# A causal convolution of 31 taps on TensorE: 32 time phases in place of 16, and the phase-to-partition move by VectorE transposes in place of DMAs

## The chip, the cores and the metric

The kernel runs on the 8 cores of one Trainium2 chip. Each core holds one half (4096 positions) of one of four sequences and computes both layers for it. Cores don't talk to each other. The time of a run is the device time of the slowest core in microseconds (us); the times of several runs are given by their median.

## The reference

Two mixer layers with residuals over `x` of shape (4, 8192, 1024), with 16 meta tokens ahead of each sequence. Layer A is a gated convolution of 3 taps, layer B a Conformer convolution of 31 taps. Only layer B is touched here:

```python
def causal_dwconv(u, w, b):      # out[t, c] = b[c] + sum_k w[k, c] * u[t - (K-1) + k, c]
    ...
def mixer_conformer_conv(h, w_in, conv_w, conv_b, ln_g, ln_b, w_out):
    proj = jnp.einsum("btd,de->bte", h, w_in)                 # (B, T, 3*D_INNER)
    ua, ub, z = jnp.split(proj, 3, axis=-1)
    u = ua * jax.nn.sigmoid(ub)                                # GLU
    v = jax.nn.silu(layernorm(causal_dwconv(u, conv_w, conv_b), ln_g, ln_b))
    return jnp.einsum("bte,ed->btd", jax.nn.silu(z) * v, w_out)
# K_CONF = 31, D_MODEL = 1024, D_INNER = 2048; then h = h + y, and a last RMSNorm
```

## The kernel before

The program has no scheduler. Each engine's program (`pe_program`, `act_program`, `dve_program`, `pool_program`, `sp_program`) is an order written out by hand, and semaphores tie them together. An instruction that waits holds up all behind it on its engine.

**Stages.** Layer A's projections (L353, to 931 us), its output projection with the transposes into `HN` (L372, L385, to 1178 us), then layer B: for each of 16 blocks `j` of 128 channels (`JC` = 16) a *step* of 9 tiles `t`. Each tile is one `proj_ab` (L402): 8 matmuls for the gate half and 8 for the value half, 460 positions wide. ScalarE's `gate` (L594) takes the gate half, and VectorE's `glu` (L798) writes `U`. After `proj_ab(j, t)` come one or more blocks `conv(j - 1, g2)` (L420) for the channel block before. From 1709 us on the z projection (L440) runs, with the last convolution blocks between, and then the output projection (L480).

**The buffers of the projection.** `proj_ab` has two pairs of PSUM banks. Unit `u = 9 * j + t` waits for `s_u >= u - 1`, so for the `glu` of unit `u - 2`. This is the place at which VectorE can hold up TensorE.

**The convolution.** Time is cut into `PH` = 16 phases: position `t = 16 q + p`. `U[channel][p][q]` holds the GLU output, 128 channels on the partitions. For the convolution a partition must hold one phase of one of 8 channels, so `UR[(p, c8)][g][q]` is filled by 16 DMAs for each `j` (`move_u`, L1170, on SyncE's queue), each of 128 pieces of 516 bytes. A group `g` (16 of them) is then 3 matmuls (shifts `d` = 0, 1, 2) of 256 columns with weight tiles `CW[g][d]`, 128x128. These are Toeplitz tiles that VectorE makes with `build_cw` (L809): rows `VT` (f32) times a mask `E8` (f32), 4 pieces of 1536 elements for each `j`. A block `conv(j, g2)` is two groups, so 6 matmuls. Four PSUM banks are cycled, and ScalarE (even `g2`, L606) and VectorE (odd `g2`, L822) empty them into `CVS` as two instructions of 256 elements each. A *quad* of four groups is then squared (`conv_sq`, ScalarE, L614), added up by VectorE (`add_sq`, L831) and GpSimd (`add_cv`, L1051), and stored by SyncE to `CVd` (L1176).

**The tail.** When all quads are stored, SyncE loads `CVB` tiles from `CVd` (L1182, 128 loads, 8 buffers, 256 KB each in pieces of 1 KB). Ahead of them on the same queue stands one load of 4 MB, `WOB` (L1250). VectorE scales and shifts each tile (L859, L864), ScalarE applies SiLU (L626), VectorE gates (L870), and TensorE's output projection reads the result.

```python
def proj_ab(j, t):           # pe_program
    e.wait_ge(s_sg, u - 1)
    e.wait_ge(s_u, u - 1)
def move_u(j, p):            # sp_program
    e.dma_start(out=UR[j % 2][8 * p:8 * p + 8], in_=U[j % 2][:, p, :])
```

Of the kernel before, what the change touches and what calls it, by code (L numbers as in the profile page):

```python
# [69 lines left out]

def conv_at(j, t):
    if j == 1:
        return {6: [0, 1, 2], 7: [3, 4, 5], 8: [6, 7]}.get(t, [])
    return [t - 1] if j > 1 and t > 0 else []


def quads_at(j, t):
    if j == 1:
        return {6: [0], 7: [1, 2], 8: [3]}.get(t, [])
    return [t // 2 - 1] if j > 1 and t > 0 and t % 2 == 0 else []  # L80


def phases_at(j, t):
    if j == 0:
        return range(PH) if t == NT - 1 else range(0)
    return range(FLAT[t] // NQ, FLAT[t + 1] // NQ)
# [45 lines left out]
def build_nc():  # L132
# [19 lines left out]
    with ExitStack() as es:  # L152
# [41 lines left out]
        CW = [at(f"CW{i}", [16, 3, 128], BF16, 66048 + 12288 * i) for i in range(2)]  # L194
        VT = [at(f"VT{i}", [768], F32, 90624 + 3072 * i) for i in range(2)]
        WAB = [at(f"WAB{i}", [2, KC, 128], BF16, 98816 + 4096 * i) for i in range(4)]
        UR = [at(f"UR{i}", [16, NQ], BF16, 115232 + 8256 * i) for i in range(2)]
        U = [at(f"U{i}", [PH, NQ], BF16, 140000 - 8256 * i) for i in range(2)]
        CVS = [at(f"CVS{i}", [4, QV], F32, 148256 + 4096 * i) for i in range(4)]
# [1134 lines left out]
```

## Time and profile before

| | us |
|---|---|
| median of 3 runs | 2168.89 (2168.79 to 2169.75) |
| the profiled execution | 2169.4 |
| its span on the slowest core (2) | 2168.4 |
| spans of the eight cores | 2163.9 to 2168.4 |
| TensorE matmul, busy | 2131.6 (98%) |
| VectorE / ScalarE / GpSimd, busy | 1343.4 / 697.7 / 329.5 |

The profiled execution is 0.5 us above the median. Its own time is 1.0 us above its span. "Busy" on TensorE is the union of overlapping matmuls, so the distance between the starts of two groups in the timeline, not the mean duration of one, tells what a matmul costs in a stream. VectorE's durations also overlap a little: the next instruction starts some 0.08 us before the listed end of the one ahead.

### The profile page before, as it was taken

What the parts mean: (1) busy time and instruction counts of PE and PEld (TensorE: products, weight loads), DVE (VectorE), ACT (ScalarE), POOL (GpSimd) and SP (SyncE); (2) the same over time, 40 slices, a digit from 0 to 9 for tenths busy, and PEclk for the clock granted to TensorE, in tenths of its full rate; (3) what the DMA queues carried; (4) which work ended last, traced back from release to release, by engine and by line L of the source; (5) the groups of instructions that cost most, each with busy time, mean ns of one, the idle gap of its engine ahead of it and who ended that gap; (6) DMA issues with size and microseconds to landing.
All of it is one profiled execution on the core that took longest, in us unless ns stands there. A gap on an engine that the chain in (4) does not pass through costs nothing.

```text
span 2168.4 us, 35470 instructions; the slowest of 8 cores (2163.9 to 2168.4 us)
## 1 busy us (share of the span) xinstructions
PE 2131.6 (98%) x11216; PEld 1088.0 (50%) x11328; DVE 1343.4 (62%) x1934; ACT 697.7 (32%) x1151; POOL 329.5 (15%) x433
## 2 busy tenths in 40 slices
PE   6999999999999999999999999999999999999998
PEld 3555454545454545444445455555555544444443
DVE  5876665656665666543333466666666568888873
ACT  5641111111111111112223233333333454555541
POOL 2410000000000000000010132323233301111112
PEclk9999999999999999999999999999999999999999
DMA  7715130204141200247883465555554485676644
GB/s 214 205 36 117 42 74 20 60 20 78 38 79 40 60 18 30 74 127 230 233 238 108 84 144 120 137 134 124 129 127 124 104 230 173 160 212 179 178 131 140
DMA packets 154698, 258.53 MB, mean 119 GB/s; under 512 B 11697, under 2 KB 114257, under 8 KB 151826
## 3 DMA queue, kind: packets, MB, share of 16 engines
q1 hardware_dynamic: 137842, 186.48, 30.1%
q0 software_dynamic: 16672, 69.77, 15.2%
q8 instruction: 95, 1.56, 0.3%
q14 instruction: 89, 0.73, 0.1%
HBM read 191.94 MB, written 88.24 MB: 129 GB/s over the span
## 4 chain that ended last, share of the span: by engine, by line
PE 94%; DMA 2%; DVE 1%; issue 1%; SPq 1%; ACT 0%; POOL 0%; DVEq 0%; ACTq 0%; POOLq 0%
PE D L353 41%; PE D L402 19%; PE D L372 10%; PE D L480 10%; PE D L440 9%; PE D L420 4%; DMA XS<-xin 1%; DMA CVB<-CVd 1%; PE D L385 1%; PE D L339 1%; SPq L1170 1%; DMA UR<-U 0%; DVE ACC L831 0%; PE D L472 0%; DMA CVd<-CVS 0%
## 5 line engine op out<-in xcount | busy, mean ns | idle before, releaser
L353 PE MATMUL D<-HN,WA 128*128 128x512 bf16 (+2 forms) x4550 | 897.8, 358 | 4.4 <-ACT HN L555 1.4
L353 PEld LDWEIGHTS D<-HN,WA 128*128 128x128 bf16 x4608 | 450.8, 98 | 440.0 <-issue 6.2
L402 PE MATMUL D<-HN,WAB 128*128 128x460 bf16 (+4 forms) x2304 | 466.6, 357 | 0.9 <-DVE U L798 0.9
L402 PEld LDWEIGHTS D<-HN,WAB 128*128 128x128 bf16 x2304 | 224.8, 98 | 204.4 <-issue 1.6
L372 PE MATMUL D<-WOA,GT 128*128 128x512 bf16 (+1 forms) x1030 | 230.7, 379 | 1.5 <-issue 0.2
L440 PE MATMUL D<-HN,WZ 128*128 128x512 bf16 x1024 | 226.3, 379 | 1.3 <-ACT SZB L621 1.3
L756 DVE SCALAR_TENSOR_TENSOR AA<-PC,PAR,AA 128x512 f32<-128x512 f32 (+2 forms) x288 | 200.4, 696 | 31.4 <-DVE AA L752 1.8
L747 DVE TENSOR_TENSOR PC<-D,XV 128x512 f32<-128x512 f32 (+2 forms) x144 | 91.5, 636 | 198.4 <-PE D L353 198.2
L798 DVE SCALAR_TENSOR_TENSOR U<-SG,D 128x460 bf16<-128x460 f32 (+3 forms) x144 | 91.0, 632 | 193.1 <-PE D L402 189.3
L1051 POOL TENSOR_TENSOR ACC<-ACC,CVS 128x1024 f32<-128x1024 f32 x64 | 152.4, 2382 | 362.1 <-DVE CVS L822 356.6
L575 ACT ACTIVATE SZA<-D 128x512 f32<-128x512 f32 (+2 forms) x144 | 79.5, 552 | 329.6 <-PE D L353 329.6
L568 ACT ACTIVATE XV<-D 128x512 f32<-128x512 f32 (+2 forms) x144 | 79.5, 552 | 327.7 <-PE D L353 327.7
L1003 POOL TENSOR_TENSOR RS<-MS,CST 128x1 f32<-128x1 f32 (+1 forms) x98 | 84.1, 858 | 632.9 <-DVE MS L716 629.9
L372 PEld LDWEIGHTS D<-WOA,GT 128*128 128x128 bf16 (+1 forms) x1056 | 101.9, 98 | 117.9 <-issue 0.8
L440 PEld LDWEIGHTS D<-HN,WZ 128*128 128x128 bf16 x1024 | 99.9, 98 | 120.8 <-issue 2.5
L480 PE MATMUL D<-WOB,SZB 128*128 128x512 bf16 x716 | 158.0, 379 | 1.1
L626 ACT ACTIVATE CVB<-CVB,PAR 128x512 f32<-128x512 f32 x128 | 104.0, 813 | 122.2 <-DVE CVB L864 122.0
L1018 POOL COPY PC<-PC 128x2 f32<-128x2 f32 x128 | 25.8, 202 | 736.4 <-DVE PC L747 736.4
L614 ACT ACTIVATE SQ<-CVS 128x1024 f32<-128x1024 f32 x64 | 67.6, 1057 | 170.9 <-DVE CVS L822 164.6
L480 PEld LDWEIGHTS D<-WOB,SZB 128*128 128x128 bf16 x736 | 72.0, 98 | 86.8
L809 DVE TENSOR_TENSOR CW<-VT,E 128x1536 bf16<-128x1536 f32 x64 | 114.2, 1785 | 0.0
L769 DVE TENSOR_TENSOR GS<-AA,SZA 128x512 bf16<-128x512 f32 (+2 forms) x144 | 91.7, 637 | 35.6 <-DVE AA L764 35.6
(92 smaller groups left out, 1628.4 us busy)
## 6 DMA issues: line engine op xcount, KB each, us to landing
CVd<-CVS SPq DMA_DIRECT2D x64, 512.0 KB, 3.8
CVB<-CVd SPq DMA_DIRECT2D x128, 256.0 KB, 3.8
UR<-U SPq DMA_DIRECT2D x256, 64.5 KB
XS<-xin SPq DMA_DIRECT2D x32, 512.0 KB, 5.0
XR<-xin SPq DMA_DIRECT2D x32, 512.0 KB, 4.9
H2d<-H SPq DMA_DIRECT2D x32, 512.0 KB, 5.7
OB<-H2d POOLq DMA_DIRECT2D x32, 512.0 KB, 4.1
out<-OB POOLq DMA_DIRECT2D x31, 512.0 KB, 4.5
```

Source lines behind the costliest of these rows:

```text
L353: ins = e.matmul(bank, lhsT=WA[j % 4][:, wi, kc, :], rhs=HN[:, kc, TOFF[t]:TOFF[t] + TLEN[t]], start=(kc == 0), stop=(kc == KC - 1))
L372: ins = e.matmul(pt[0:n, h * 512:(h + 1) * 512], lhsT=GT[t % 2][:, j, o - TOFF[t]:o - TOFF[t] + n], rhs=WOA[:, j, h * 512:(h + 1) * 512], ...
L402: ins = e.matmul(bank, lhsT=WAB[j % 4][:, h, kc, :], rhs=b_view(j, t, HN[:, kc]), start=(kc == 0), stop=(kc == KC - 1))
L440: ins = e.matmul(bank, lhsT=WZ[j][:, kc, :], rhs=HNP[:, kc, 2 * i:2 * i + 2, 2:2 + QV], start=(kc == 0), stop=(kc == KC - 1))
L480: ins = e.matmul(pt[:, h * 512:(h + 1) * 512], lhsT=sz_slot(i, j)[:, b * 128:(b + 1) * 128], rhs=WOB[:, j, h * 512:(h + 1) * 512], start=( ...
L626: e.activation(out=CVB[n % NCV][:], in_=CVB[n % NCV][:], func=AF.Silu, scale=PARJ[:, j, 4:5], bias=PARJ[:, j, 5:6]).then_inc(s_va, 1)
L747: e.tensor_tensor(out=pc[:, 2:n + 2], in0=banks[a_bank("cg", u)][:, 0:n], in1=XV[u % 3][:, 0:n], op=ALU.mult).then_inc(s_pc, 1)
L756: e.scalar_tensor_tensor(out=a, in0=pc[:, k:n + k], scalar=PARJ[:, j, k:k + 1], in1=a, op0=ALU.mult, op1=ALU.add).then_inc(s_tap, 1)
L769: e.tensor_tensor(out=GS[u % 8][:, 0:n], in0=a, in1=SZA[u % 3][:, 0:n], op=ALU.mult).then_inc(s_g, 1)
L798: e.scalar_tensor_tensor(out=b_view(j, t, U[j % 2][:].rearrange("a p q -> a (p q)")), in0=b_split(j, SG[u % 3][:, 0:n]), scalar=1.0, in1=b ...
L809: e.tensor_tensor(out=w, in0=v.unsqueeze(2).to_broadcast([128, 192, 8]), in1=E8[:].unsqueeze(1).to_broadcast([128, 192, 8]), op=ALU.mult). ...
L1051: e.tensor_tensor(out=ACC[0][:], in0=ACC[0][:], in1=CVS[qd % 4][:], op=ALU.add).then_inc(s_acc1, 1)
```

## The change

- `PH` = 32. A partition is one of 32 phases of one of 4 channels (`CH` = 4, channel outermost: partition = 32 c + p), there are 32 groups (`GP`), a row has 128 outputs (`QV`) or 129 inputs (`NQ`), and only 2 shifts (`ND`) are left. A block `conv(j, g2)` is four groups (`GU`) of 2 matmuls, 128 columns each.
- `move_u` and its 256 DMAs are gone. VectorE's `turn(j, k)`, four for each `j`, transposes blocks of 32x32 from `U` to `UR`, 1056 or 1024 elements a partition. The turns of block `j - 1` stand in step `j` behind the `glu` of tiles 0 and 1.
- The Toeplitz rows come by GpSimd's casting queue as bf16 (`vp` grows from 384 KB to 1 MB as f32 in HBM for each `j`), the mask `EB` is bf16, and a piece of `build_cw` has 2048 elements, innermost 32 contiguous.
- ScalarE empties a bank by four instructions of 128 elements, VectorE by one of 512.
- `store_cv` is 4 DMAs of 32 partitions in place of one of 128. `CVB` loads come in pieces of 512 bytes.
- Convolution blocks follow tiles 3 to 8 (`CONV_AT`) from `j` = 1 on. Before, `j` = 1 had all 8 behind tiles 6 to 8, and `j` > 1 one behind each of tiles 1 to 8. `WAB` has 3 buffers in place of 4. In the z stage the convolution and what follows it stand 2 tiles later.
- `HN` is read with 32 short rows in place of 16 by `proj_ab(0, t)`, and 4 rows of 128 in place of 2 of 256 by the z projection. `PAR` has 38 columns for each block in place of 22.

```diff
-PH = 16
+PH = 32
+CH = 128 // PH
+GP = 128 // CH
+GU = GP // 8
...
+TP = 512 // QV
+HQ = HALO // PH
+ND = HQ + 1
-NPARW = 4 + 2 + 16
+NPARW = 4 + 2 + GP
+NWAB = 3
...
+CONV_AT = {3: [0], 4: [1, 2], 5: [3], 6: [4, 5], 7: [6], 8: [7]}
+QUAD_AT = {4: [0], 5: [1], 6: [2], 8: [3]}
+BUILD_AT = {2: 0, 3: 1, 4: 2, 7: 3}
+TURN_AT = {0: [0, 1], 1: [2, 3]}
+TURNQ = [0, 33, 65, 97, NQ]
+CZ = 5
...
                 if g2 == 0:
-                    e.wait_ge(d_ur[j % 2], 16 * PH * (j // 2 + 1))
+                    e.wait_ge(s_ut, 4 * (j + 1))
...
-                for gl in range(2):
-                    g = 2 * g2 + gl
-                    for d in range(3):
-                        ins = e.matmul(bank[:, gl * QV:(gl + 1) * QV], lhsT=CW[j % 2][:, g, d, :], rhs=UR[j % 2][:, g, 2 - d:2 - d + QV],
-                                       start=(d == 0), stop=(d == 2))
+                for gl in range(GU):
+                    g = GU * g2 + gl
+                    for d in range(ND):
+                        ins = e.matmul(bank[:, gl * QV:(gl + 1) * QV], lhsT=CW[j % 2][:, g, d, :], rhs=UR[j % 2][:, g, HQ - d:HQ - d + QV],
+                                       start=(d == 0), stop=(d == ND - 1))
...
+            def turn(j, k):
+                if k == 0:
+                    e.wait_ge(s_u, NT * (j + 1))
+                    if j >= 2:
+                        e.wait_ge(s_cv, 8 * (j - 1))
...
+                q0, q1 = TURNQ[k], TURNQ[k + 1]
+                e.transpose(out=UR[j % 2][:, :, q0:q1].rearrange("a g q -> a q g"),
+                            in_=U[j % 2][:, :, q0:q1].rearrange("a p q -> a q p")).then_inc(s_ut, 1)
...
-                e.dma_start(out=CVd[j, :, 4 * k:4 * k + 4, :], in_=CVS[qd % 4][:]).then_inc(d_cvs[qd % 4], 16)
+                for c in range(CH):
+                    e.dma_start(out=CVd[j, :, c, 2 * GU * k:2 * GU * (k + 1), :],
+                                in_=CVS[qd % 4][PH * c:PH * c + PH]).then_inc(d_cvs[qd % 4], 16)
...
-                e.dma_start(out=CVB[n % NCV][:], in_=CVd[j].rearrange("(p c) g q -> p (c g) q", p=PH)[2 * i:2 * i + 2].rearrange("p c q -> c p q")).then_inc(d_cv[n % NCV], 16)
+                e.dma_start(out=CVB[n % NCV][:], in_=CVd[j, TP * i:TP * i + TP].rearrange("p c g q -> (c g) p q")).then_inc(d_cv[n % NCV], 16)
```

On TensorE, the change of channel block 1 to 2 in layer B, in the kernel before (`UR` is the convolution's input, `WAB` the projection's weights; a trailing number is the buffer):

```order
L420 MATMUL D<-UR_120,CW_112 128x256 x12
L402 MATMUL D<-HN,WAB_118 128x460 x32
L420 MATMUL D<-UR_121,CW_113 128x256 x6
L402 MATMUL D<-HN,WAB_118 128x460 x16
L420 MATMUL D<-UR_121,CW_113 128x256 x6
```

The same place in the changed kernel:

```order
L428 MATMUL D<-UR_120,CW_113 128x128 x8
L407 MATMUL D<-HN,WAB_117 128x460 x64
L428 MATMUL D<-UR_121,CW_114 128x128 x8
L407 MATMUL D<-HN,WAB_117 128x460 x16
L428 MATMUL D<-UR_121,CW_114 128x128 x16
```

A block is 8 matmuls of 128 columns in place of 6 of 256, and the first one of a step stands behind four projection tiles in place of two.

On VectorE, the start of a step in the kernel before (the first row is tile 0's `glu`, the second `add_sq`, `CW` is `build_cw`):

```order
L798 SCALAR_TENSOR_TENSOR U_123<-SG_130,D 128x460
L831 TENSOR_TENSOR ACC_134<-ACC_134,SQ_129 128x1024
L798 SCALAR_TENSOR_TENSOR U_123<-SG_131,D 128x460
L809 TENSOR_TENSOR CW_113<-VT_115,E_97 128x1536
L798 SCALAR_TENSOR_TENSOR U_123<-SG_132,D 128x460
```

and in the changed kernel, from the second turn on:

```order
L817 STREAM_TRANSPOSE UR_121<-U_123 128x32x32
L804 SCALAR_TENSOR_TENSOR U_122<-SG_129,D 128x460
L817 STREAM_TRANSPOSE UR_121<-U_123 128x32x32 x2
L804 SCALAR_TENSOR_TENSOR U_122<-SG_130,D 128x460
L828 TENSOR_TENSOR CW_113<-VT_118,EB 128x2048
L804 SCALAR_TENSOR_TENSOR U_122<-SG_128,D 128x460
L828 TENSOR_TENSOR CW_113<-VT_118,EB 128x2048
```

Two turns now stand ahead of the `glu` of tile 1 and two ahead of that of tile 2; `build_cw` begins a tile later.

## Rows read from the trace of the kernel before

**Rows 1.** The page: TensorE's busy time, and the chain that ended last.
```profile
PE 2131.6 (98%) x11216; PEld 1088.0 (50%) x11328; DVE 1343.4 (62%) x1934; ACT 697.7 (32%) x1151; POOL 329.5 (15%) x433
...
PE 94%; DMA 2%; DVE 1%; issue 1%; SPq 1%; ACT 0%; POOL 0%; DVEq 0%; ACTq 0%; POOLq 0%
```

**Rows 2.** What TensorE waited for: us in total, times, longest us.
```profile
PE D L339 <- DVE XN L726: 14.4, 5, 4.2
PE D L420 <- DMA UR<-U: 3.1, 2, 2.0
...
PE D L402 <- DVE U L798: 0.9, 2, 0.6
```

**Rows 3.** Windows: one step of layer B, and the start of the kernel.
```profile
1345.24:1378.37 33.13, 33.13 (x193) 18.77 (x192) 20.40 (x26) 12.12 (x21) 10.46 (x6) 1.00 0.56 132
```
```profile
10.00:31.00 21.00, 8.79 (x54) 5.18 (x55) 7.07 (x12) 11.16 (x17) 3.45 (x7) 0.95 1.01 281
```

**Rows 4.** Timeline of TensorE in a step: start us, us, engine, line.
```profile
1351.29 0.82 PE L420 MATMUL D<-UR,CW 128*128 128x256 bf16 x6
1351.94 3.27 PE L402 MATMUL D<-HN,WAB 128*128 128x460 bf16 x16
```

**Rows 5.** Timeline of TensorE and its weight loads at layer A's transposes.
```profile
1177.13 1.06 PE L385 MATMUL D<-IDB,HT 128*128 128x128 bf16 x16
1178.03 4.28 PE L402 MATMUL D<-HN,WAB 128*128 128x416 bf16 x23
```
```profile
1000.44 0.65 PEld L385 LDWEIGHTS D<-IDB,HT 128*128 128x128 bf16 x8
```

**Rows 6.** Groups by line and form: busy, mean ns of one, idle before.
```profile
L353 PE MATMUL D<-HN,WA 128*128 128x512 bf16 x2502 | 551.9, 379 | 3.1
...
L809 DVE TENSOR_TENSOR CW<-VT,E 128x1536 bf16<-128x1536 f32 x64 | 114.2, 1785 | 0.0
...
L402 PE MATMUL D<-HN,WAB 128*128 128x512 bf16 x80 | 18.3, 387 | 0.0
```

**Rows 7.** Timeline of VectorE in a step, and at the kernel's start.
```profile
1348.59 0.63 DVE L798 SCALAR_TENSOR_TENSOR U<-SG,D 128x460 bf16<-128x460 f32 x1 [2.16 <-PE D L402]
1349.14 1.22 DVE L831 TENSOR_TENSOR ACC<-ACC,SQ 128x1024 f32<-128x1024 f32 x1
```
```profile
1.98 0.37 DVE L916 TENSOR_REDUCE E<-IDF 128x8 f32<-128x128 f32 x1
2.27 0.28 DVE L917 TENSOR_REDUCE MASKP<-IDF 128x16 f32<-128x128 f32 x1
...
18.76 1.29 DVE L925 CAST WA<-WST 128x1024 bf16<-128x1024 f32 x2
```

**Rows 8.** DMA packets, 1221 to 1231 us (`UR` alone), then 1968 to 1971 (`CVB` alone).
```profile
q1 hardware_dynamic: 1368, 0.69, 67.2%
```
```profile
q1 hardware_dynamic: 217, 0.21, 19.6%
```

**Rows 9.** DMA packets, MB and share of the 16 engines, 1850 to 2050 us.
```profile
q1 hardware_dynamic: 21098, 21.40, 40.3%
q0 software_dynamic: 4320, 15.73, 25.0%
```

**Rows 10.** The chain at the end of the convolution, and the wait it ends in.
```profile
1735.26 5.13 DMA CVd<-CVS
1740.56 18.89 DMA CVB<-CVd
```
```profile
1762.57 39.87 PE L440 MATMUL D<-HN,WZ 128*128 128x512 bf16 x184 [1.31 <-ACT SZB L621]
```

**Rows 11.** SyncE's issues of the stores of `CVS`: min/median/max ns.
```profile
L1176 SPq DMA_DIRECT2D CVd<-CVS x64: 320/337/767, 1235.8 to 1735.3; - x64
```

**Rows 12.** Timeline of VectorE in the tail: two gates of the first `CVB` tiles.
```profile
1762.95 0.68 DVE L870 TENSOR_TENSOR SZB<-CVB,SZB 128x512 bf16<-128x512 f32 x1
...
1764.75 0.69 DVE L870 TENSOR_TENSOR SZB<-CVB,SZB 128x512 bf16<-128x512 f32 x1
```

More of the change, by code:

```diff
@@ L68 @@
 FLAT = [min(460 * t, TOK) for t in range(NT + 1)]
+CONV_AT = {3: [0], 4: [1, 2], 5: [3], 6: [4, 5], 7: [6], 8: [7]}
[4 more added lines that the diff above has]
+CZ = 5
 def conv_at(j, t):
-    if j == 1:
-        return {6: [0, 1, 2], 7: [3, 4, 5], 8: [6, 7]}.get(t, [])
-    return [t - 1] if j > 1 and t > 0 else []
+    return CONV_AT.get(t, []) if j > 0 else []
 def quads_at(j, t):
[L78 to L86, printed above, removed]
+    return QUAD_AT.get(t, []) if j > 0 else []
 NCV = 8
@@ L193, in build_nc @@
         JK2 = at("JK2", [D], BF16, 182816)
[L194 to L199, printed above, removed]
@@ L208, in build_nc @@
-        WOB = at("WOB", [JC, D], BF16, 115232)
-        CVB = [at(f"CVB{i}", [2, QV], F32, 148256 + 2048 * i) for i in range(NCV)]
-        OB = [at(f"OB{i}", [D], F32, o) for i, o in enumerate((172832, 164640, 168736))]
-        SELC = at("SELC", [2], F32, 201664)
-        SEL = at("SEL", [2, 128], F32, 176928)
-        JK3 = at("JK3", [D], BF16, 176928)
-        RSTD = [at(f"RSTD{i}", [2, QV], F32, 178976 + 2048 * i) for i in range(2)]
-        MR = [at(f"MR{i}", [2, QV], F32, 183072 + 2048 * i) for i in range(2)]
@@ new lines, in build_nc @@
+        SZB = [[at(f"SZB{g}_{i}", [512], BF16, 66048 + 16384 * g + 1024 * i) for i in range(JC)] for g in range(2)]
+        WOB = at("WOB", [JC, D], BF16, 119296)
+        CVB = [at(f"CVB{i}", [TP, QV], F32, 152320 + 2048 * i) for i in range(NCV)]
+        OB = [at(f"OB{i}", [D], F32, 168704 + 4096 * i) for i in range(3)]
+        SELC = at("SELC", [TP], F32, 202704)
+        SEL = at("SEL", [TP, 128], F32, 180992)
+        JK3 = at("JK3", [D], BF16, 180992)
+        RSTD = [at(f"RSTD{i}", [TP, QV], F32, 183040 + 2048 * i) for i in range(2)]
@@ L219, in sz_slot @@
+        MR = [at(f"MR{i}", [TP, QV], F32, 187136 + 2048 * i) for i in range(2)]
+        CA = at("CA", [QV], F32, 210944)
+        CB = at("CB", [QV], F32, 211456)
         def sz_slot(i, j):
@@ L454, in spread_rows @@
                 for a, src in ((0, CB), (1, CA)):
-                    for p in range(2):
+                    for p in range(TP):
                         ins = e.matmul(banks[cbank[2 + a]][:, p * QV:(p + 1) * QV], lhsT=SEL[0:PH, p, :], rhs=src[0:PH, :], start=True, stop=True)
@@ L957, in dve_program @@
                         add_sq(4 * (j - 2) + 3)
-                    if t % 2 == 1:
-                        build_cw(j, t // 2)
+                    if j > 0:
+                        for k in TURN_AT.get(t, []):
+                            turn(j - 1, k)
+                    if t in BUILD_AT:
+                        build_cw(j, BUILD_AT[t])
+            for k in range(4):
+                turn(JC - 1, k)
             add_sq(4 * (JC - 2) + 3)
```

238 lines of the change are left out of this document (121 added, 117 removed).

## The prediction, made before the changed kernel was run

> **What bounds the kernel now.** I read the page first. TensorE is busy for 98% of the span and carries 94% of the chain that ended last; VectorE is at 62% [rows 1]. Then who TensorE waited for: a few single waits, the largest at the kernel's start and at the first convolution of layer B [rows 2]. In a middle step of layer B TensorE is busy for all of 33.13 us at a granted clock of 1.00, which is the 2.4 GHz level, while VectorE has 20.40 us of work, ScalarE 12.12, GpSimd 10.46 and the DMA engines are at 0.56 [rows 3]. So time is saved only by what TensorE has less to do, or by its waits, and lost only where another engine becomes late enough to hold it.
>
> **TensorE's convolution.** A block of 6 matmuls of 256 columns starts at 1351.29 and the projection behind it at 1351.94, so it takes 0.65 us, 109 ns a matmul [rows 4]. After the change a block is 8 matmuls of 128 columns, each with weights of its own. The nearest row is layer A's transposes: 16 matmuls of 128 columns, each with its own weight load, start at 1177.13, and the next group at 1178.03: 0.90 us, 56 ns each [rows 5]. It is the same width, the same number of loads and a stream of the same kind, so I take it: a block costs 8 x 56 = 0.45 us. There are 8 blocks for each of 16 channel blocks, 128 in all, so the gain is 128 x (0.65 - 0.45) = 25.6 us. The other bound is the weight loads: 8 of them fill 0.65 us, the last lasting 0.10, so their starts are 79 ns apart on average [rows 5] (the first is early, which stretches this figure). At 79 ns a block costs 0.63 us and the gain is 2.6 us.
>
> The Trainium skill speaks against the change here: "TensorE: Matmul & The Clock Gate", in the section on the back-to-back issue gap, gives about 81 ns for each matmul of 128 columns in a sustained stream of load and matmul pairs. By it the block would cost 0.65 us, and nothing would be gained on TensorE. By the transposes' rows the trace does not agree, at 56 ns.
>
> **The first convolution.** TensorE waited 3.1 us for `UR`'s DMAs and 0.9 us for `U` behind them [rows 2], since 16 of these DMAs start only when `U` of block 0 is whole and all blocks were pressed into three tiles. The DMAs are gone and the convolution starts behind tile 3 with the turns three tiles earlier: -4.0 us. If something else is late at that place the gain may be nothing.
>
> **VectorE's turns.** This is the step that decides. The page shows no transpose on VectorE. If it moves one element a cycle, a turn of 1056 elements costs a little over the 1.22 us that `add_sq` of 1024 takes [rows 7]: 1.25 us. Below it lies the cast that moves 1024 elements in 0.69 us (two in 1.29, overlapping) [rows 7]. Above it lies a strided read. A turn reads and writes 2-byte elements 258 bytes apart. The one row with a stride like it is the start's reduction over elements 32 bytes apart: 0.37 us against 0.28 for the same 128 elements in a row [rows 7]. That is 0.09 us, 0.7 ns for an element, and makes 1056 elements 2.0 us. If the write pays it as well it is 2.75 us.
>
> What lies beside it: let T be the end of tile 0's projection. A tile's projection is 3.11 us (3.76 between the starts of blocks less the block's 0.65). VectorE then does `glu` (0.55 from start to start), `add_sq` (1.14), two turns, `glu`, two turns, `glu` [rows 7]. With y for a turn from start to start (its duration less 0.08), the second `glu` ends at T + 2.24 + 2y, the last turn at T + 2.24 + 4y and the third `glu` at T + 2.79 + 4y. TensorE asks for the second at T + 6.22, for all turns at T + 9.33 (the block behind tile 3), and for the third at T + 9.33 + 0.45 = T + 9.78. So nothing is held as long as y is under 1.75, a turn of 1.83 us. At 1.25 us the slack is 2.3 us, and the cost nothing. I take 1.25, since an engine that streams one element each cycle is what all its long rows show, and one small reduction is thin evidence for the other. The chance of the other stays large.
>
> The rest of the step is covered. `build_cw` may cost 1.79 x 2048/1536 = 2.38 us a piece at the f32 rate [rows 6], half with two bf16 a cycle; the pieces stand behind tiles 2, 3, 4 and 7, where a tile gives 3.11 us or more and `glu` and one evacuation take 1.3. The sum for VectorE is then 9 x 0.55 + 4 x 1.14 + 4 x 0.7 + 4 x 2.3 + 4 x 1.17 = 26.2 us of a step of 33.13 - 1.6 = 31.5. ScalarE gains about 2 us of its 12, GpSimd two DMA issues. The DMA engines lose `UR`: 67.2% of 160 us for 1368 packets is 79 ns a packet [rows 8], 2048 packets or 10 us for each step, and get 1 MB of rows to cast back, so they fall. If this cover were gone, each us that VectorE is late past 1.83 us a turn costs four times itself in every step.
>
> **What is added.** `proj_ab(0, t)` reads rows half as long. With 16 rows a 512-wide matmul is listed at 387 ns against 379 without them [rows 6]; doubling them costs as much again, 8 ns x 144 = +1.2 us (bounds 0 and 4). `PAR` grows by 128 KB ahead of two blocks of `x`, at 281 GB/s in a stretch whose blocks TensorE waits for [rows 2, 3]: +0.5 us. In the tail, a quad's store is four issues of 0.34 us on SyncE where it was one [rows 11], and behind the last one stands the chain store, `WOB`, first `CVB`, 24 us long, that ends in TensorE's wait of 1.31 us [rows 10]. The convolution and the z tiles keep their distance (both moved by two), so this chain, 1.0 us longer, adds 1.0 us (bounds 0 and 3.5). At the end nothing else moves.
>
> **The sum**, on the profiled execution: 2169.4 - 25.6 - 4.0 + 1.2 + 0.5 + 1.0 = 2142.5 us. The median stands 0.5 lower: 2142.0.
>
> **Rivals.**
> *Turns pay for the stride on one side.* At 2.0 us y is 1.92, the third `glu` ends at T + 10.47 and TensorE is held 0.7 us in each of 15 steps: +10 us, 2152. At twice the cycles (2.35 us) it is 2.1 us in a step, +31 and 2173, so this case runs up to no gain. For it: the reduction [rows 7]. Against: that row is one instruction of 128 elements. The Trainium skill's "SBUF — State Buffer", in its section on the DMA port swizzle, states such a penalty whenever each access falls into a new line of 16 bytes, which would make the turns slow; the reduction agrees with it (0.37 against 0.28 us), though it settles no price.
>
> *Slower: turns pay on both sides.* At 2.75 us y is 2.67, and each step holds TensorE 2.79 + 10.68 - 9.78 = 3.7 us behind tile 3: 15 x 3.7 = +55 us, 2197. The gain of 26.9 us over 15 steps is used up at 1.8 us a step, that is at y = 2.2, a turn of 2.28 us. For it: both patterns stride 258 bytes. Against: reading and writing usually overlap, as a copy of 1024 costs no more than an add.
>
> *Weight loads set the pace.* At 79 ns the block gains 2.6 us: 2142.0 + 23.0 = 2165. Against it: 16 loads and matmuls in 0.90 us [rows 5].
>
> *The tail turns DMA-bound.* `CVB` pieces halve to 512 bytes and double in number, 512 for each load. Alone a piece of 1 KB takes 19.6% x 48 us / 217 = 43 ns, in company some 61 ns (40.3% x 3200 us / 21098) [rows 8, 9]. At 43 ns a load is 1.4 us over the 16 engines, under the 1.80 us at which VectorE takes one tile in the first stretch [rows 12]: hidden. At the 79 ns of `UR`'s 516-byte packets it is 2.5 us, and with `OB` and `out` (25% [rows 9]) over 3 us, so 32 tiles take 96 us from the first landing at 1759.4 (1740.56 + 18.89 [rows 10]). The 32nd is needed at about 1837: z ends at 1802.4 [rows 10], then come four output blocks of 32 matmuls and four z tiles, 34.5 us at 216 ns each matmul. That is 78 us: +18 us, 2160.
>
> **Chances.** My forecast 0.55; one side 0.15; both sides 0.12; weight loads 0.08; tail 0.10. Within 0.2% (4.3 us, about what a measurement can tell from no change) means 2164.6 to 2173.2. Faster: 0.55 + 0.12 (of one side) + 0.04 (half of weight loads) + 0.10 = 0.81; same 0.03 + 0.04 = 0.07; slower 0.12. The range goes from 2136 (the added costs at nothing, 2.7 us, and some give at the first convolution and the stores) to 2166, past the tail's 2160 and the weight loads' 2165. It leaves out both sides and the end of one side, about 0.15.
>
> **What would show it.** Right: a step of 31.5 us with TensorE busy throughout, blocks of 0.45 us, turns of 1.25 us, and no wait at the first convolution. Wrong on turns: their mean over 1.83 us and TensorE's wait on `U` or `UR` behind tile 3 in every step. Wrong on loads: blocks near 0.63 us. Wrong on the tail: VectorE's scaling waiting on `CVB` again and again, and TensorE on the gates between 1800 and 2100 us. The forecast falls if turns last over 1.83 us, if blocks exceed 0.5 us, or if a queue that I took as covered is late.

## The result, and the profile after

The changed kernel takes 2368.38 us (median) where the kernel before takes 2169.35 beside it: a ratio of 1.0914 (95% interval 1.0903 to 1.0925), so 199 us or 9% slower. The forecast was 2142.0, the range 2136 to 2166. In some of the experiments one or more cores ran at a lower granted clock for reasons outside the kernel; there the numbers are those of the undisturbed cores.

The page of the changed kernel shows TensorE no longer full and VectorE on the chain that ended last, where [rows 1] had 98% and 94%:

```profile
PE 2178.5 (92%) x11480; PEld 1091.3 (46%) x11592; DVE 1583.1 (67%) x1937; ACT 728.7 (31%) x1279; POOL 371.9 (16%) x449
...
PE 86%; DVE 8%; issue 4%; DMA 2%; SPq 0%; ACT 0%; DVEq 0%; POOL 0%; ACTq 0%; POOLq 0%
```

Who TensorE waited for (us in total, times, longest), to be held against [rows 2]. `UR`'s DMAs are gone, and two waits on VectorE stand there in every step:

```profile
PE D L407 <- DVE U L804: 84.4, 15, 5.7
PE D L428 <- DVE UR L817: 69.3, 16, 9.3
```

Both are one lateness: 84.4 us are waits for `glu` of tile 1, behind two turns, and 69.3 waits for the last turn. A group by form (busy us, mean ns of one) gives its size, 4.8 us for a turn (the 16 turns of 1056 elements take 4.88, so the mean of all 64 is 4.83):

```profile
L817 DVE STREAM_TRANSPOSE UR<-U 128x1024 bf16<-128x1024 bf16 x48 | 224.9, 4815 | 0.0
```

One step in VectorE's timeline (start us, us). The first `glu` starts at 1441.41, the third ends only at 1462.5:

```profile
1441.41 0.63 DVE L804 SCALAR_TENSOR_TENSOR U<-SG,D 128x460 bf16<-128x460 f32 x1 [2.35 <-PE D L407]
1441.96 1.22 DVE L850 TENSOR_TENSOR ACC<-ACC,SQ 128x1024 f32<-128x1024 f32 x1
1443.10 9.38 DVE L817 STREAM_TRANSPOSE UR<-U 128x1056 bf16<-128x1056 bf16 x2
1452.12 0.83 DVE L804 SCALAR_TENSOR_TENSOR U<-SG,D 128x460 bf16<-128x460 f32 x1
1452.87 9.18 DVE L817 STREAM_TRANSPOSE UR<-U 128x1024 bf16<-128x1024 bf16 x2
1461.68 0.83 DVE L804 SCALAR_TENSOR_TENSOR U<-SG,D 128x460 bf16<-128x460 f32 x1
```

and the same step on TensorE, from the block that opens it:

```profile
1417.14 0.85 PE L428 MATMUL D<-UR,CW 128*128 128x128 bf16 x8 [4.75 <-DVE UR L817]
1417.80 4.74 PE L407 MATMUL D<-HN,WAB 128*128 128x460 bf16 x16
...
1453.09 5.83 PE L407 MATMUL D<-HN,WAB 128*128 128x460 bf16 x16 [5.71 <-DVE U L804]
1462.41 1.01 PE L428 MATMUL D<-UR,CW 128*128 128x128 bf16 x8 [3.49 <-DVE UR L817]
1463.22 4.22 PE L407 MATMUL D<-HN,WAB 128*128 128x460 bf16 x16
1467.28 1.07 PE L428 MATMUL D<-UR,CW 128*128 128x128 bf16 x16
1468.19 3.27 PE L407 MATMUL D<-HN,WAB 128*128 128x460 bf16 x16
1471.29 0.62 PE L428 MATMUL D<-UR,CW 128*128 128x128 bf16 x8
1471.75 3.27 PE L407 MATMUL D<-HN,WAB 128*128 128x460 bf16 x16
```

The last block runs from 1471.29 to 1471.75: 0.46 us at full speed, as forecast. Those behind a wait do not. The windows of the whole step and of what stands behind its two waits (columns as in [rows 3]; the last but two is the granted clock) show 0.55 and 0.71, between the two levels of 1.2 and 2.4 GHz:

```profile
1417.14:1462.41 45.27, 36.07 (x208) 18.90 (x209) 35.75 (x26) 13.20 (x29) 13.08 (x7) 0.88 0.37 77
...
1453.10:1458.90 5.80, 5.80 (x16) 2.17 (x16) 5.80 (x2) 0.55 (x1) 0.00 (x0) 0.55 0.00 0
1462.40:1467.20 4.80, 4.79 (x24) 2.65 (x25) 2.91 (x4) 1.69 (x5) 0.00 (x0) 0.71 0.00 0
```

A step is 45.27 us where 31.5 was forecast. 13.8 us in each of 15 steps are 206 us, and after the last projection the turns of block 15 hold TensorE once more, 9.3 us. Together they are 216 of the 226 us by which the result exceeds the forecast.

### The profile page after: what moved, and what is told of

It is laid out like the page before. It is cut to its first block, busy times and chain, and to the rows that moved or that the text cites. A ratio compares the mean times of both kernels' runs of the same rounds, so it can differ in the third digit from the quotient of the medians.

```text
span 2367.6 us, 35947 instructions; the slowest of 8 cores (2360.3 to 2367.6 us)
## 1 busy us (share of the span) xinstructions
PE 2178.5 (92%) x11480; PEld 1091.3 (46%) x11592; DVE 1583.1 (67%) x1937; ACT 728.7 (31%) x1279; POOL 371.9 (16%) x449
## 4 chain that ended last, share of the span: by engine, by line
PE 86%; DVE 8%; issue 4%; DMA 2%; SPq 0%; ACT 0%; DVEq 0%; POOL 0%; ACTq 0%; POOLq 0%
PE D L358 37%; PE D L407 18%; PE D L377 10%; PE D L488 9%; PE D L448 8%; DVE UR L817 7%; PE D L428 3%; DMA CVB<-CVd 1%; DMA XS<-xin 1%; PE D L390 1%; PE D L344 1%; DVE U L804 1%; PE D L480 0%; DVE ACC L850 0%; ACT SQ L622 0%
## 5 line engine op out<-in xcount | busy, mean ns | idle before, releaser
L407 PE MATMUL D<-HN,WAB 128*128 128x460 bf16 (+4 forms) x2304 | 524.4, 389 | 84.4 <-DVE U L804 84.4
L407 PEld LDWEIGHTS D<-HN,WAB 128*128 128x128 bf16 x2304 | 237.0, 105 | 336.5 <-issue 160.9
L817 DVE STREAM_TRANSPOSE UR<-U 128x1056 bf16<-128x1056 bf16 (+1 forms) x64 | 297.0, 4830 | 0.0
L1083 POOL TENSOR_TENSOR ACC<-ACC,CVS 128x1024 f32<-128x1024 f32 x64 | 185.7, 2901 | 513.8 <-ACT CVS L614 379.2
L448 PE MATMUL D<-HN,WZ 128*128 128x512 bf16 x1024 | 231.4, 385 | 2.8 <-ACT SZB L629 2.8
L804 DVE SCALAR_TENSOR_TENSOR U<-SG,D 128x460 bf16<-128x460 f32 (+3 forms) x144 | 96.7, 671 | 161.0 <-PE D L407 160.4
L602 ACT ACTIVATE SG<-D 128x460 f32<-128x460 f32 (+3 forms) x144 | 79.0, 548 | 268.4 <-PE D L407 268.3
L428 PE MATMUL D<-UR,CW 128*128 128x128 bf16 x1024 | 79.8, 229 | 69.3 <-DVE UR L817 69.3
L614 ACT ACTIVATE CVS<-D,PAR 128x128 f32<-128x128 f32 x256 | 73.1, 368 | 180.0 <-PE D L428 180.0
```

The lines of the kernel that those rows point to most:

```text
L407: ins = e.matmul(bank, lhsT=WAB[j % NWAB][:, h, kc, :], rhs=b_view(j, t, HN[:, kc]), start=(kc == 0), stop=(kc == KC - 1))
L428: ins = e.matmul(bank[:, gl * QV:(gl + 1) * QV], lhsT=CW[j % 2][:, g, d, :], rhs=UR[j % 2][:, g, HQ - d:HQ - d + QV], start=(d == 0), stop ...
L448: ins = e.matmul(bank, lhsT=WZ[j][:, kc, :], rhs=HNP[:, kc, TP * i:TP * i + TP, HQ:HQ + QV], start=(kc == 0), stop=(kc == KC - 1))
L804: e.scalar_tensor_tensor(out=b_view(j, t, U[j % 2][:].rearrange("a p q -> a (p q)")), in0=b_split(j, SG[u % 3][:, 0:n]), scalar=1.0, in1=b ...
L817: e.transpose(out=UR[j % 2][:, :, q0:q1].rearrange("a g q -> a q g"), in_=U[j % 2][:, :, q0:q1].rearrange("a p q -> a q p")).then_inc(s_ut, 1)
L1083: e.tensor_tensor(out=ACC[0][:], in0=ACC[0][:], in1=CVS[qd % 4][:], op=ALU.add).then_inc(s_acc1, 1)
```

## The experiments

**1. Turns in place of which VectorE copies.** Elements stand in wrong places; all else is the changed kernel.

```diff
-                e.transpose(out=UR[j % 2][:, :, q0:q1].rearrange("a g q -> a q g"),
-                            in_=U[j % 2][:, :, q0:q1].rearrange("a p q -> a q p")).then_inc(s_ut, 1)
+                e.tensor_copy(out=UR[j % 2][:].rearrange("a g q -> a (g q)")[:, 32 * q0:32 * q1],
+                            in_=U[j % 2][:].rearrange("a p q -> a (p q)")[:, 32 * q0:32 * q1]).then_inc(s_ut, 1)
```

> The changed kernel, but each of VectorE's 64 turns is a plain copy of the same 1056 or 1024 bf16 elements, dense on both sides (the data that the convolution gets are not transposed, so that part of the computation is left out). Theory: the turns' length (4.83 us each in the changed kernel) is all that is wrong; everything else of the change works as forecast. Then the copies take under 0.7 us, no step is held, a step is 31.5 us and the kernel takes 2140 to 2146 us. Rival: part of the 199 us comes from elsewhere (3 weight buffers in place of 4, GpSimd's longer adds, the casting loads, the later convolution); then TensorE still waits in the steps and the time is over 2150 us.

Measured: 2147.66 us, copies of 0.42 us (median), and no wait on `U` or `UR`. The step in its windows:

```profile
1443.66:1475.17 31.51, 31.51 (x209) 17.71 (x208) 19.14 (x25) 13.26 (x29) 12.77 (x6) 1.00 0.47 99
```

It is 31.51 us, TensorE busy throughout at a clock of 1.00. So what the turns take beyond a copy's time costs 221 us, and everything else of the forecast adds up to within 6 us of it.

**2 to 4. Which side of the turn is dear.** The same transposes, with reads, writes or both made dense (32x32 blocks in a row; elements again in wrong places). The reading side:

```diff
-                            in_=U[j % 2][:, :, q0:q1].rearrange("a p q -> a q p")).then_inc(s_ut, 1)
+                            in_=U[j % 2][:].rearrange("a p q -> a (p q)")[:, 32 * q0:32 * q1].rearrange("a (q p) -> a q p", p=PH)).then_inc(s_ut, 1)
```

> The changed kernel, but a turn reads its elements in a row and writes them with the stride of 258 bytes as before (wrong elements go to the convolution). If the strided read is what costs, a turn falls from 4.83 us to about 1.25 us and the kernel to about 2145 us. If the strided write costs, a turn stays at 4.8 us and the kernel at 2368 us. If both cost alike, a turn takes about 3 us and the kernel some 2142 + 16 x (2.79 + 4 x 2.95 - 9.78) = 2219 us, plus what the lower clock adds.

> The changed kernel, but a turn reads with the stride of 258 bytes as before and writes in a row. If the strided read costs, a turn stays at 4.8 us and the kernel at 2368 us. If the strided write costs, a turn falls to about 1.25 us and the kernel to about 2145 us. If both cost alike, about 3 us and 2219 us or a little more.

> The changed kernel, but a turn reads and writes in a row. If the stride is the whole cost, a turn takes one cycle an element, 1.25 us, TensorE is not held and the kernel takes about 2145 us. If the transposing of 2-byte elements costs by itself, the turn stays over 2 us whatever the pattern; at 4.8 us the kernel stays at 2368 us.

Measured, by form, in the kernels with the read dense, with the write dense, and with both dense:

```profile
L817 DVE STREAM_TRANSPOSE UR<-U 128x1024 bf16<-128x1024 bf16 x48 | 225.0, 4819 | 0.0
```
```profile
L817 DVE STREAM_TRANSPOSE UR<-U 128x1024 bf16<-128x1024 bf16 x48 | 91.9, 1940 | 0.0
```
```profile
L817 DVE STREAM_TRANSPOSE UR<-U 128x1024 bf16<-128x1024 bf16 x48 | 56.8, 1209 | 0.0
```

Making the read dense changes nothing (4.82 us, 2368.02 us in all). Making the write dense takes the turn to 1.94 us and the undisturbed cores to 2159.0 to 2163.9 us, with two short waits of TensorE, 0.3 and 0.7 us, left in each step. With both dense it is 1.21 us, which is the price that the forecast took, and the undisturbed cores need 2138.7 to 2144.8 us. The write is the dear side, and the read hides behind it.

**5. Prices by stride.** The turns of blocks 2 to 15 each get a type and a stride of their own, and wait for each other.

```diff
...
+                    e.wait_ge(s_ut, 4 * j + k)
+                    dt, rs, ws = PRICES[4 * (j - 2) + k]
...
+                    e.transpose(out=pat(URF[j % 2], ws, n), in_=pat(UF[j % 2], rs, n)).then_inc(s_ut, 1)
```

> A table of prices: in the changed kernel each of the 56 turns from channel block 2 on has its own element size (2 or 4 bytes), read stride and write stride (1 to 129 elements); the convolution gets wrong elements and the turns wait for each other, so only the turns' own durations count. Dense on both sides: 1.2 us for 1024 elements. If the write's price comes from each element falling into another stretch of memory, it steps up at some stride (16 or 32 bytes) and is flat beyond, for 2 and 4 bytes alike. If it comes from writing 2 bytes of a 4-byte word, it is there from a stride of 2 elements on for bf16 and absent for 4-byte elements at any stride. If odd strides (129 elements, 2 bytes off a word) matter, 128 and 129 differ.

Measured: each row below holds two turns (shortest / middle / longest ns, so the two are the ends), in this order: write strides of 1 and 2 elements; 4 and 8 (the latter with 256 elements only); 64 and 128; read strides of 64 and 128; both at 32, and read 64 with write 129; then f32 with writes of 1 and 2 elements, and f32 with writes of 16 elements (512 of them) and 32.

```profile
L837 DVE STREAM_TRANSPOSE UR<-U x2: 1240/1283/1326, 1306.3 to 1307.6; 128x1024 bf16<-128x1024 bf16 x2
L837 DVE STREAM_TRANSPOSE UR<-U x2: 1328/1882/2435, 1309.3 to 1311.9; 128x1024 bf16<-128x1024 bf16 x1, 128x256 bf16<-128x256 bf16 x1
L837 DVE STREAM_TRANSPOSE UR<-U x2: 4721/4725/4729, 1345.3 to 1350.2; 128x1024 bf16<-128x1024 bf16 x2
L837 DVE STREAM_TRANSPOSE UR<-U x2: 1929/1930/1930, 1419.8 to 1421.9; 128x1024 bf16<-128x1024 bf16 x2
L837 DVE STREAM_TRANSPOSE UR<-U x2: 4644/4704/4765, 1455.6 to 1460.4; 128x1024 bf16<-128x1024 bf16 x2
L837 DVE STREAM_TRANSPOSE UR<-U x2: 1239/1242/1246, 1491.5 to 1492.8; 128x1024 f32<-128x1024 f32 x2
L837 DVE STREAM_TRANSPOSE UR<-U x2: 1036/1504/1973, 1523.0 to 1524.1; 128x512 f32<-128x512 f32 x1, 128x1024 f32<-128x1024 f32 x1
```

Per element: dense 1.2 ns. Strided reads of either type, from 16 bytes on, 1.9 ns. Strided writes of 4 bytes, from 16 bytes on, 1.9 ns (1973 / 1024); at 8 bytes apart they cost no more than dense ones. Strided writes of 2 bytes 2.4 ns at 8 bytes apart and 4.6 ns (4725 / 1024) from 16 bytes on, whatever the distance. These are prices with 1024 elements; the turns at 16 bytes had only 256 or 512, and list 0.2 to 0.6 ns more for each. Both sides together cost the dearer of them (4.64 us), not their sum. An f32 turn of 1024 elements is as long as a bf16 one when dense (1.24 us), so a turn of pairs moves twice as much in a given time.

None of the three explanations in the expectation fits. The writes of 2 and of 4 bytes do not step up alike, a 2-byte write 4 bytes apart is nearly free (1.33 us) while 4-byte writes do pay at larger strides, and a stride of 129 elements (4708 ns) costs what one of 128 does. The price of the write is measured; why it is so high stays open.

**6. Dense writes, strided columns for TensorE.** This kernel does the complete computation, with `UR` kept as `[q][g]`, so that VectorE writes 32 elements in a row and TensorE reads its columns 64 bytes apart.

```diff
...
-                        ins = e.matmul(bank[:, gl * QV:(gl + 1) * QV], lhsT=CW[j % 2][:, g, d, :], rhs=UR[j % 2][:, g, HQ - d:HQ - d + QV],
+                        ins = e.matmul(bank[:, gl * QV:(gl + 1) * QV], lhsT=CW[j % 2][:, g, d, :], rhs=UR[j % 2][:, HQ - d:HQ - d + QV, g],
...
-                e.transpose(out=UR[j % 2][:, :, q0:q1].rearrange("a g q -> a q g"),
+                e.transpose(out=UR[j % 2][:, q0:q1, :],
```

> The changed kernel with UR laid out with the group innermost (row q holds 32 groups), so that a turn still reads U with the stride of 258 bytes but writes in a row, and TensorE reads the convolution's columns 64 bytes apart. Computes everything. Turns should take 1.95 us as in the run with dense writes. If TensorE reads a column a cycle whatever the stride, a block stays at 0.45 us and the kernel takes 2160 to 2164 us, the 13 us of waits at tile 3 included. Rival: TensorE pays for the stride too; at two cycles a column a block takes 0.85 us or more and the kernel some 128 x 0.43 = 55 us more, about 2215 us.

Measured: turns of 1.94 us, and 2349.5 to 2356.7 us on the undisturbed cores, 194 more than with dense writes alone. The time has moved to TensorE's blocks:

```profile
1452.22 1.89 PE L428 MATMUL D<-UR,CW 128*128 128x128 bf16 x8 [0.66 <-DVE UR L817]
1453.93 4.97 PE L407 MATMUL D<-HN,WAB 128*128 128x460 bf16 x16
```

A block takes 1.71 us instead of 0.46, 3.8 times as long; 128 x 1.25 us are 160 of the 194. Most of the rest is one projection in a step that takes 1.7 us longer, here the one behind the first block. On core 3, an undisturbed one, the two rows take 1.71 and 4.81 us from start to start as well; the projection's granted clock is 0.64 there, though the waits ahead of it are only 0.25 and 0.73 us. Moving the stride to the other engine is no way out.

**7. Pairs, as a price.** A turn of 512 f32 pairs; elements stand in wrong places.

```diff
...
+                e.transpose(out=URF[j % 2][:, 0:4096].bitcast(F32).rearrange("a (p q) -> a p q", p=32)[:, :, 16 * k:16 * k + 16].rearrange("a p q -> a q p"),
+                            in_=UF[j % 2][:, 0:4096].bitcast(F32).rearrange("a (p q) -> a p q", p=32)[:, :, 16 * k:16 * k + 16].rearrange("a p q -> a q p")).then_inc(s_ut, 1)
```

> The changed kernel with each turn moving 512 elements of 4 bytes (two neighbouring positions each) with strides of 256 bytes on both sides, in place of 1024 of 2 bytes (the elements that the convolution gets are wrong). If the price is one for each element, a turn takes 2.4 us, the third GLU of a step is 2.79 + 4 x 2.3 - 9.78 = 2.2 us late and the kernel takes about 2180 us. If 4-byte writes cost no more than reads (1.7 cycles an element), a turn takes 1.05 us and the kernel about 2147 us.

Measured: 2147.73 us, turns of 1.06 us, no wait on `U` or `UR`.

**8. Pairs, the complete computation.** A pair of neighbouring positions of one phase is moved as one f32. The halo column (the one before the 128 outputs of a phase) gets a place of its own in `HN` and `U` and a small turn, so that pairs are aligned.

```diff
-                e.transpose(out=UR[j % 2][:, :, q0:q1].rearrange("a g q -> a q g"),
-                            in_=U[j % 2][:, :, q0:q1].rearrange("a p q -> a q p")).then_inc(s_ut, 1)
+                    e.transpose(out=UR[j % 2][:, :, 1:2].rearrange("a g q -> a q g"), in_=U[j % 2][:, 0:HALO].unsqueeze(1))
...
+                pairs = U[j % 2][:, HALO:HALO + OUTT].bitcast(F32).rearrange("a (p q) -> a q p", p=PH)
+                turned = URF[j % 2][:].bitcast(F32).rearrange("a (g q) -> a q g", g=GP)
+                e.transpose(out=turned[:, 1 + q0:1 + q1], in_=pairs[:, q0:q1]).then_inc(s_ut, 1)
```

> The complete computation with turns of pairs. A pair of neighbouring bf16 positions of one phase is moved as one f32, 64 pairs for each phase and channel, so a turn has 512 elements in place of 1024 and no 2-byte write; the one halo column of each block is turned apart, 32 elements of bf16, once a step. The halo stands in a row of its own in HN and U, so that pairs are aligned. My theory (the time of a turn is a price for each element, and 2-byte writes are the dear ones) expects a turn of 1.06 us as in the run with pairs before this one, the small turn under 0.4 us, a step of 31.5 us with TensorE never held behind tile 3, and 2147 to 2149 us, 1% faster than the kernel before. The rival (the other experiments were fast since they left the true layout, and the real one has another cost, in the projections of block 0 with a halo of its own, or in the odd turn) expects a wait of TensorE on U or UR in each step, and over 2160 us.

Measured: 2142.60 us against 2170.53 beside it, a ratio of 0.9875 (0.9858 to 0.9893). It beats both kernels, the one before by 1.2%, and ends where the forecast for the changed kernel stood. That is luck: it is 5.1 us faster than experiment 1, as its rows in `HN` lie back to back (3.5 us in block 0's projection and 1.6 in z, see the small terms below). Its turns by form:

```profile
L847 DVE STREAM_TRANSPOSE UR<-U 128x512 f32<-128x512 f32 x64 | 66.9, 1122 | 0.0
L843 DVE STREAM_TRANSPOSE UR<-U 128x32 bf16<-128x32 bf16 x16 | 5.1, 319 | 0.0
```

**9. Only VectorE's time varied.** Each turn is dense but done twice (elements in wrong places), which tests the formula for the hold apart from any strided access.

```diff
...
+                for i in range(2):
+                    if i == 1:
+                        e.wait_ge(s_ut, 8 * j + 2 * k + 1)
...
```

> The changed kernel with each turn done dense (1024 elements in a row, read and written, so elements stand in wrong places) and twice, the second waiting for the first: the only thing varied is how long VectorE is kept, about 2.3 to 2.45 us where a dense turn takes 1.20. My formula for the hold of TensorE in a step is 2.79 + 4y - 9.78 with y from start to start. At y = 2.3 it is 2.2 us in each of 15 steps, +33, and a half-speed block and projection behind the wait may add some tenths each: 2180 to 2190 us, with TensorE's wait on VectorE once or twice in each step. The rival (the loss came from strided access itself, of SBUF ports that TensorE's reads share, and not from the time that VectorE is late) expects 2148 us, as with dense turns done once.

Measured: 2208.3 us, more than expected. The step's two waits on TensorE, then tile 0's `glu` and the last two doubled turns on VectorE:

```profile
1498.39 9.48 PE L407 MATMUL D<-HN,WAB 128*128 128x460 bf16 x48
1509.39 3.27 PE L407 MATMUL D<-HN,WAB 128*128 128x460 bf16 x16 [1.51 <-DVE U L804]
1514.59 0.61 PE L428 MATMUL D<-UR,CW 128*128 128x128 bf16 x8 [1.93 <-DVE UR L820]
1515.04 3.27 PE L407 MATMUL D<-HN,WAB 128*128 128x460 bf16 x16
```
```profile
1501.91 0.63 DVE L804 SCALAR_TENSOR_TENSOR U<-SG,D 128x460 bf16<-128x460 f32 x1 [2.35 <-PE D L407]
1509.17 5.06 DVE L820 STREAM_TRANSPOSE UR<-U 128x1024 bf16<-128x1024 bf16 x4
```

The waits are listed with 3.44 us together, counted from the listed end of a matmul. From block to block (1479.31 to 1514.59) a step is 35.28 us, so it is held for 3.77. A doubled turn takes 2.5 us from start to start, and my formula gives 2.79 + 4 x 2.5 - 9.78 = 3.0. It lacks two terms. `glu` of tile 0 starts not at T but 0.41 us behind it (T = 1498.39 + 3.11 = 1501.50; the row has it waiting for TensorE). And TensorE's block starts 0.36 us behind the end of the last turn (1509.17 + 5.06 = 1514.23), so this turn sets the hold, and not the third `glu`: the block stands at T + 13.09, asked for at T + 9.33, 3.76 us late. VectorE's lateness by itself holds TensorE; the rival (strided access disturbs TensorE's own reads) would have had 2148 us.

**10. The turns spread out.** The changed kernel, complete, with its slow turns one behind each of tiles 0 to 3. The convolution blocks and the pieces of `build_cw` move back to make room.

```diff
-CONV_AT = {3: [0], 4: [1, 2], 5: [3], 6: [4, 5], 7: [6], 8: [7]}
+CONV_AT = {5: [0, 1], 6: [2, 3], 7: [4, 5], 8: [6, 7]}
...
-BUILD_AT = {2: 0, 3: 1, 4: 2, 7: 3}
+BUILD_AT = {4: 0, 5: 1, 6: 2, 7: 3}
-TURN_AT = {0: [0, 1], 1: [2, 3]}
+TURN_AT = {0: [0], 1: [1], 2: [2], 3: [3]}
```

> The changed kernel complete, with its 4.83 us turns, but one turn behind the glu of each of tiles 0 to 3 in place of two behind tiles 0 and 1, the convolution blocks behind tiles 5 to 8, and the pieces of build_cw behind tiles 4 to 7. Theory: what is lost is a late glu, since a tile's projection lasts 3.11 us and two turns 9.5; spread out, each tile still gets 0.55 + 4.75 us of VectorE's work where 3.11 are to be had, and 4 x 4.75 + 17.2 = 36.2 us of work in a step exceed TensorE's 31.5. So VectorE bounds the step at 36.2 us or more: 2147 + 15 x 4.7 = 2217 us at least, some 150 us better than the 2368 of the changed kernel, and still slower than before. The rival (placement is the whole fault) expects no more than 2165 us; if the step's time is set by something else that the turns hold up, such as the half clock behind each wait, it stays above 2300.

Measured: 2315.98 us. Better than two and two by 52 us, but far over my lower bound of 2217. The step in its windows:

```profile
1451.25:1493.24 41.99, 34.01 (x210) 17.82 (x209) 40.03 (x25) 13.12 (x30) 14.14 (x8) 0.96 0.41 83
```

VectorE is busy for 40.03 of 41.99 us: it bounds the step, as expected, but with 3.8 us more work than my sum of 36.2. The reason is `build_cw`. Its third and fourth piece take 3.37 us where the others take 1.20, for each now falls under one of GpSimd's additions (VectorE's row, then GpSimd's), 4.3 us in a step:

```profile
1494.98 3.37 DVE L828 TENSOR_TENSOR CW<-VT,EB 128x2048 bf16<-128x2048 bf16 x1
```
```profile
1494.14 3.13 POOL L1083 TENSOR_TENSOR ACC<-ACC,CVS 128x1024 f32<-128x1024 f32 x1 [0.58 <-DVE CVS L841]
```

GpSimd is done at 1497.27, and `build_cw` ends 1.08 us later, about its own length alone. So it waited, and did not run slowly. The time lies above the 2300 us that the expectation gave to the rival of the lower clock, but VectorE's idle time leaves that rival little: it is 1.96 us in a step, 29 us in 15. The Trainium skill's "SBUF — State Buffer" (the section on the two separate sides) says that VectorE and GpSimd hold a shared port pair exclusively for a whole instruction; these two rows agree.

**11 and 12. The load of `WOB` behind the first loads of `CVB`**, on the version with pairs, since a wait of TensorE on `SZB` was left there:

```diff
-            e.wait_ge(s_cv, 8 * JC)
-            e.wait_ge(d_wobb, 64)
-            e.dma_start(out=WOB[:].rearrange("a j d -> a (j d)"), in_=wobb[:, :]).then_inc(d_wob, 16)
...
             for n in range(4):
                 load_cv(n)
+            e.wait_ge(s_cv, 8 * JC)
+            e.wait_ge(d_wobb, 64)
+            e.dma_start(out=WOB[:].rearrange("a j d -> a (j d)"), in_=wobb[:, :]).then_inc(d_wob, 16)
```

As run, the first kernel has it behind the first four loads (the diff above), not behind the eight that its expectation names; the second has it behind all eight.

> The version with pairs, and one change in SyncE's order: the load of WOB (4 MB, first used by TensorE some 65 us later) is issued behind the first eight loads of CVB in place of ahead of the first. In the version with pairs the first CVB took 21.5 us from issue to landing behind WOB, and that chain ended in a wait of TensorE of 3.56 us, after which the granted clock was 0.53 for 5.8 us. Theory: the wait goes, and the half clock behind it, 3.6 + 2.7 = 6.3 us, of which the kernel before had only its wait of 1.3: 2136 us. The rival (the first CVB is held by the stores of the statistics and of CVd, not by WOB, or WOB now comes late for the output projection, whose first matmul stands at 1775 us) expects 2142 us or more, with a wait on CVB, RSTD or WOB in place of this one.

> The version with pairs, with the load of WOB behind all of the first eight loads of CVB (the run before this one had it behind the first four, not eight as its expectation says; there loads 4 to 7 took 20 to 25 us, and TensorE waited 0.2 to 3.9 us by core for SZB, since the scaling of tile 4 then waited for its CVB). Theory: the wait is a DMA's that stands behind WOB's 4 MB, so with eight buffers ahead VectorE has 8 x 1.8 = 14.4 us of work before it needs a load from behind WOB; the wait and the half clock go in all cores: 2136 to 2138 us. The rival: WOB only hands the delay on, to loads 8 and later and to the rows of statistics, which stand behind it now, and the wait of 2 to 4 us comes some us later: 2142 to 2145 us.

Measured: 2142.9 to 2145.1 us behind four loads (a ratio of 0.9880, 0.9862 to 0.9898, to the kernel before), and 2142.2 to 2145.4 behind eight (0.9870, 0.9852 to 0.9889). Neither beats the version with pairs. On some cores the wait is gone or down to 0.5 us, and these end at 2134 to 2135 us. On others it only comes later, which the second kernel shows in the waits of its core 2, then of its core 0:

```profile
PE D L471 <- ACT HN L656: 4.7, 1, 4.7
```
```profile
PE D L471 <- ACT HN L656: 0.5, 1, 0.5
```

Ahead of it, on core 2, VectorE had waited 9.2 us for a `CVB` load that stands behind `WOB`. So the rival holds for the slowest core: what is moved ahead of 4 MB only hands the delay to what now stands behind them. Why cores differ was not tried.

## Why the prediction was wrong

**The step that failed** is the price of a turn. The sum took 1.25 us on the ground that an engine moves one element a cycle, and the widest bound was 2.75 us. It is 4.83.
- *One element a cycle*, the pace of `add_sq`, holds for dense operands (1.21 us for 1024 in experiment 4), and was assumed of a pattern that has no dense side.
- *The strided read* was priced by [rows 7]'s reduction at 0.7 ns an element more, 2.0 us for a turn. Experiment 3 has 1.94 to 2.03 us. The row that I called thin evidence was right to 3%, and the rival's time (2152 us, 2159 to 2164 measured) missed by the two terms that experiment 9 adds to the formula and the small terms below.
- *The write* was priced as a second read, 0.7 ns. That is the term that was mis-sized, and with it the upper bound: a strided 2-byte write costs 4.6 ns an element, 3.4 more than a dense one. None of the rows that it drew on has such a write, so the bound should have been left open upward. Worse, I added the two sides, and they overlap.

The range followed from that bound. The slower rival had the mechanism, one of the two places (behind tile 3, in every step; the longer wait, 5.71 us, stands ahead of tile 3) and nearly the break-even (2.28 us; with the two terms of experiment 9 it is 2.1, an estimate) and only 0.12 of the chance, at 2197 us.

The measured step can be added up from the rows. Tile 0's projection starts at 1437.90, so T is 1441.01. TensorE asks for the last turn at T + 9.33 = 1450.34 and starts the block at 1462.41, 12.1 us late. The block and the projection that open the step, at 1417.14 behind the wait before, take 0.66 and 4.57 us, 1.7 us more together than at full speed. That is 13.7, against 13.76 measured (45.27 - 31.51). The formula with a turn of 4.83 us would give 12.0 for the first part (12.4 with the 0.41), which is close by luck: it takes 4.75 us for a turn, where from the first of two turns to the `glu` behind them there are 9.02 us, 4.5 each, and it lacks the second term of experiment 9.

**The steps that held**, as the runs without slow turns show them:
- *TensorE's blocks*: 0.45 us forecast, 0.45 to 0.46 measured (56 ns a matmul), by layer A's transposes as the nearest row. The weight-load rival is out. So, here, is the 81 ns that the Trainium skill's "TensorE: Matmul & The Clock Gate" gives in its section on the back-to-back issue gap.
- *The step*: 31.5 forecast, 31.51 measured. The cover for `build_cw` (1.21 us a piece, half of what the sum allowed) and the evacuations held.
- *The first convolution*: its wait is gone in experiment 1, as forecast. The 4.0 us were those of the slowest core; on the other seven the two waits were 2.0 to 2.1 us.
- *The tail* is not bound by DMAs; that rival is out.

**Small terms that missed**, from experiment 1 against the kernel before (spans 2146.5 and 2168.4). Timelines of TensorE in experiment 1 and, second, in the version with pairs:

```profile
1185.38 37.85 PE L407 MATMUL D<-HN,WAB 128*128 128x384 bf16 x176
1223.07 0.62 PE L428 MATMUL D<-UR,CW 128*128 128x128 bf16 x8
...
1740.08 39.62 PE L448 MATMUL D<-HN,WZ 128*128 128x512 bf16 x168 [3.23 <-ACT SZB L629]
1779.54 27.79 PE L488 MATMUL D<-WOB,SZB 128*128 128x512 bf16 x128
1807.16 7.12 PE L448 MATMUL D<-HN,WZ 128*128 128x512 bf16 x32
1814.12 7.07 PE L488 MATMUL D<-WOB,SZB 128*128 128x512 bf16 x32
```
```profile
1184.33 35.06 PE L430 MATMUL D<-HN,WAB 128*128 128x384 bf16 x176
1219.22 0.62 PE L451 MATMUL D<-UR,CW 128*128 128x128 bf16 x8
...
1802.74 7.07 PE L471 MATMUL D<-HN,WZ 128*128 128x512 bf16 x32
1809.65 7.07 PE L511 MATMUL D<-WOB,SZB 128*128 128x512 bf16 x32
```

- *`PAR`*: +0.5 forecast; layer B's first projection starts at 1178.60 instead of 1178.03, +0.57. But the eight cores spread over 1176.2 to 1179.5 here and 1177.4 to 1179.8 before, so this term is not shown.
- *Short rows of `proj_ab(0, t)`*: +1.2 forecast, +2.1 measured. From the first projection to the first block 13 tiles take 44.0 us here (1178.60 to 1223.07, less 0.45 for transposes); in the kernel before the same 13 take 41.9 (51.2 from 1178.03 for 16 tiles, less three of 3.11). In the version with pairs, whose rows lie back to back, they take 40.5, and the 11 tiles of the rows above 34.9 where they are 37.7 here.
- *Short rows of the z projection* were not in the sum. 32 matmuls take 6.96 us there and 6.91 with pairs: 0.05 us for each of 32, +1.6 us.
- *The tail's chain*: +1.0 forecast. `CVB`'s first load took 21.4 us instead of 18.89 [rows 10] and TensorE's wait rose from 1.31 to 3.23, +1.9 (over all cores from 0 to 1.5 before to 0.8 to 3.2). Behind it 168 matmuls take 39.46 us where 21 x 1.74 = 36.5 are their time at full speed, +2.9 us at the lower clock. So +4.8.

Together these are 0.1 + 0.9 + 1.6 + 3.8 = 6.4 us over the forecast. The distance from 2142.0 to 2147.7 is 5.7, which leaves 0.7 us. Both sides are the slowest core of one execution, and cores of one execution lie some us apart, so a difference of this size says nothing.

## What to carry to other kernels

Before an operation replaces a DMA, look at both of its access patterns, the written one first: bf16 elements written 16 bytes or more apart took four times as long as in a row, and the same data as f32 pairs took less than a quarter of that. Where no row of a profile shows an access of that kind, its upper bound is open, and a price borrowed from the reading side is no bound. In a loop where one engine is full, compute the point at which the helper's lateness decides, and take the chances from how sure the price is to be under it, not from its likeliest value.
